# Sub-norms moved behind the softmax, and a shorter way from the router to the first expert product

### Which function is being tuned?

```python
def _rmsnorm(x, g):
    return x * rsqrt(mean(x * x, axis=-1) + EPS) * g
...
    oa = _diff_attention(qa, ka, va, lam, table, pos)       # 4 heads of 128
    oa = _rmsnorm(oa, subln) * (1.0 - lam_init)             # the sub-norm
    ...
    mix = concatenate([oa, ob], axis=-1)
    return mix @ w_out                                      # 1024 x 1024
...
def hier_moe(x, w_rg, b_rg, w_re, b_re, w_gate, w_up, w_down):   # 256 tokens, 16 experts in 4 groups
    g_prob = softmax(t @ w_rg + b_rg)
    g_val, g_idx = top_k(g_prob, 1)
    e_logits = (einsum('td,gde->tge', t, w_re) + b_re)[own group]
    e_val, e_idx = top_k(e_logits, 2)
    e_w = softmax(e_val)
    ...
        hg = silu(t @ w_gate[e]) * (t @ w_up[e])
        y = y + (hg * combine) @ w_down[e]
```

### Which lines change?

- Even mixer: the sub-norms of heads 0 and 1 go from step 22 to 25, that of head 2 from 25 to 26, that of head 3 stays in step 28; their squares have four buffers instead of two. The products `oa` 6 and 7 go from steps 22 and 23 to 24 and 25. The half products of `ob` 0 and 1 leave step 28; behind the loop stand 8 filler products, then chunks 0 and 1 of five tiles, chunk 2, chunk 3.
- Expert loads: the first pair's tiles are taken in the order of places 0 to 5 in the first layer and 0, 3, 1, 2, 4, 5 in the second (0, 3, 1, 4, 2, 5 before in both).
- Router products: in groups of two chunks between dense products.
- Expert entry: the first pair's one-hot is made from the ranks alone, without the overflow places; the banks are cleared ahead of the gather; the gather's first half is copied out while the second runs; the products for rows and slot weights go behind the first gate product; the number of pairs is read late. The second pair's loop body is taken out of the loop too. Three fillers go behind the second MLP's first sums.

```diff
-    HALF0 = {16 + n: n for n in range(8)}
-    SUBLN0 = {22: (0, 1), 25: (2,), 28: (3,)}
+    HALF0 = {n + (16 if n < 6 else 18): n for n in range(8)}
+    SUBLN0 = {25: (0, 1), 26: (2,), 28: (3,)}
+    SUBLN_BANK0 = {0: 0, 1: 1, 2: 2, 3: 5}
+    HIGH0 = {27: (0, 1), 28: (2,)}
-    EARLY0 = {n: b for n, b in enumerate((0, 1, 2, 3, 5))}
+    EARLY0 = {n: b for n, b in enumerate((3, 4, 0, 1, 2))}
...
-            for w in range(3):
-                for x in range(2):
-                    take_slot(3 * x + w)
-                    load_tile(3 * x + w, 3 * x + w)
+            for s in ((0, 1, 2, 3, 4, 5), (0, 3, 1, 2, 4, 5))[l]:
+                take_slot(s)
+                load_tile(s, s)
...
-            if s == 28:
-                half_product(("ob", 0), range(3), True, False)
-                half_product(("ob", 1), range(3), True, False)
...
-        for n in (2, 3, 4):
-            half_product(("ob", n), range(3), True, False)
+        keep_busy(take(("ob", 0)), 8)
+        for n in range(5):
+            half_product(("ob", n), range(2), True, False)
+        for n in range(5):
+            half_product(("ob", n), (2,), False, False)
         for n in range(5):
             half_product(("ob", n), (3,), False, True)
...
             sums(2 * l + 1)
+            if l:
+                keep_busy(psum[:, 2, :], 3)
...
-            if n == 7:
+            if n == 6:
                 pe.wait_ge(small_loaded, 48)
                 take(("logit", 0))
-                router_scores(0, range(4))
+                router_scores(0, (0, 1))
+            if n == 7:
+                router_scores(0, (2, 3))
...
+                if n == 7 and c == 0:
+                    router_scores(0, (4, 5))
...
-            router_scores(l, range(4, KC)).then_inc(psum_full, 1)
+            router_scores(l, range(4 if l else 6, KC)).then_inc(psum_full, 1)
...
+                    if first and c == 3:
+                        mm.then_inc(M["half"], 1)
...
-            take(("gather", l))
-            keep_busy(psum[:, 0, :], 7)
             got(("nat", l, 3))
-            pe.wait_ge(M["onehot"], 1)
-            gather()
-            o = take(("rows", l))
...
             pe.wait_ge(M["zeroed"], 1)
             for b in range(4):
                 pe.matmul(psum[:, 4 + b, :], yeh[:, 0:P], yeh[:, 0:512], start=True, stop=True).then_inc(M["pe"], 1)
-            pe.wait_ge(route_ready, l + 1)
-            pairs = pe.value_load(pairs_i[0:1, 0:1], min_val=EXPERTS // 2, max_val=PAIRS)
+            take(("gather", l))
+            keep_busy(psum[:, 0, :], 4)
+            pe.wait_ge(M["onehot"], 1)
+            gather(True)
+
+            def late_routing():
+
+                o = take(("rows", l))
...
+                    if first and g == 0:
+                        late_routing()
...
+            pair(0, (0, 3), 16, first=True)
+            pair(1, (6, 7), 16)
-            with pe.Fori(0, EXPERTS // 4 - 1) as i:
+            with pe.Fori(1, EXPERTS // 4 - 1) as i:
...
         for n in range(4):
+            if n == 2:
+                take(("logit", 1))
+                router_scores(1, (0, 1))
             if n == 3:
-                take(("logit", 1))
-                router_scores(1, range(4))
+                router_scores(1, (2, 3))
...
-            act.activation(sub_sq[:, h % 2, :], xn[:, h, :], ACT.Square).then_inc(subsq_ready, 1)
+            act.activation(sub_sq[:, (h + 2) % 4, :], xn[:, h, :], ACT.Square).then_inc(subsq_ready, 1)
...
-            gathered(1)
+            act.wait_ge(M["half"], 1)
+            act.activation(xe[:, 0:4, :], psum[:, 0, :].rearrange("p (c s) -> p c s", c=4), ACT.Copy).then_inc(M["xe_act"], 1)
+            act.wait_ge(M["pe"], 5)
...
+            link(v.tensor_tensor(early, rank[:, :, 0:2], const("pair0").unsqueeze(1).to_broadcast([P, 2, 2]), ALU.add))
+            link(v.scalar_tensor_tensor(out=early, in0=rank[:, :, 0:2], scalar=float(HALF), in1=early, op0=ALU.is_lt, op1=ALU.mult))
+            link(v.tensor_tensor(early_at, m16[:, :, :, 0:2], early.unsqueeze(1).to_broadcast([P, 2, 2, 2]), ALU.mult))
+            link(v.tensor_reduce(early_row.rearrange("p t k -> p k t"), early_at, AX.X, ALU.add))
+            link(v.scalar_tensor_tensor(out=eq4, in0=iota, scalar=1.0, in1=flat(early_row).unsqueeze(2).to_broadcast([P, 4, P]),
+                                        op0=ALU.add, op1=ALU.is_equal))
+            by_k = eq4.rearrange("p (t k) s -> p t k s", t=2)
+            v.tensor_tensor(oh, by_k[:, :, 0, :], by_k[:, :, 1, :], ALU.add).then_inc(M["onehot"], 1)
+            v.wait_ge(M["onehot"], 1)
...
-            link(compare(gp))
-            link(one_hots(gp))
+            link(v.tensor_scalar(gpw, gp, -float(P), None, ALU.add))
...
+            v.wait_ge(M["pe"], 5)
+            link(compare(gpw))
+            link(one_hots(gpw))
...
-            v.wait_ge(M["pe"], 1)
-            link(compare(gpw))
-            link(one_hots(gpw))
```

More of the change, by code:

```diff
@@ L67 @@
                   ("sinm", REAL), ("causal", 384), ("over", OVER), ("first64", EXPERTS), ("over64", EXPERTS),
-                  ("pairs", PAIRS), ("part", 1), ("last", 2), ("ones48", 48), ("sooner", 16), ("place", 8), ("thirds", 3),
+                  ("pairs", PAIRS), ("part", 1), ("last", 2), ("ones48", 48), ("sooner", 16), ("place", 8), ("pair0", 2), ("thirds", 3),
                   ("windows", PAIRS + 1)]:
@@ L143, in constants @@
     put("thirds", np.broadcast_to(HALF * np.arange(1, 4), (P, 3)))
+    put("pair0", np.broadcast_to(HALF * np.arange(2) + 1, (P, 2)))
     put("windows", np.broadcast_to(P * np.arange(PAIRS + 1), (P, PAIRS + 1)))
@@ L324, in plan_first_stage @@
             for h in SUBLN0.get(s, ()):
-                put(("subln", h), *((5,) if h == 0 else ()))
+                put(("subln", h), SUBLN_BANK0[h])
             if s in HALF0:
@@ L714, in program @@
     spare = cst[:, CONST["decay"][0]:CONST["decay"][0] + 8 * T0].rearrange("p (a b) -> p a b", a=8)
-    vT, head_rms, sub_sq, sub_rms = spare[:, 0:2, :], spare[:, 2:7, :], spare[:, 2:4, :], spare[:, 4:8, :]
+    vT, head_rms, sub_sq, sub_rms = spare[:, 0:2, :], spare[:, 2:7, :], spare[:, 0:4, :], spare[:, 4:8, :]
     onehot = pT[0:BUCKETS, 0, 0, :, :].rearrange("p a b -> p (a b)")
@@ L782, in program @@
     gpw = area(4, 2, 2)
+    early = area(4, 2, 2)
+    early_at = area(8, 2, 2, 2)
+    early_row = area(4, 2, 2)
     w128 = area(4, 2, 2)
@@ L862, in program @@
                 ("pe", "onehot", "xe_act", "xe_dve", "oht", "silu", "hidden", "turned", "y_high", "y_low", "zeroed",
-                 "chain"))
+                 "chain", "half"))
            for l in range(2)]
@@ L1262, in subln @@
             pe.wait_ge(subsq_ready, h + 1)
-            pe.matmul(o[:, 0:T0], const("ones"), sub_sq[:, h % 2, :], start=True, stop=True).then_inc(psum_full, 1)
+            pe.matmul(o[:, 0:T0], const("ones"), sub_sq[:, (h + 2) % 4, :], start=True, stop=True).then_inc(psum_full, 1)
         def half_product(key, chunks, first, last):
@@ L1603, in scatter, with gather @@
                 return mm
-            def gather():
+            def gather(first=False):
                 for c in range(KC):
@@ L1640, in experts, with pair @@
                 pe.matmul(psum[:, 4 + b, :], yeh[:, 0:P], yeh[:, 0:512], start=True, stop=True).then_inc(M["pe"], 1)
-            pe.wait_ge(route_ready, l + 1)
-            pairs = pe.value_load(pairs_i[0:1, 0:1], min_val=EXPERTS // 2, max_val=PAIRS)
-            def pair(p, gates, gate_loads):
+            take(("gather", l))
[4 more added lines that the diff above has]
+                o = take(("rows", l))
+                pe.wait_ge(rows_in, l + 1)
+                pe.matmul(o, const("ones"), dg[:, :, :, :].rearrange("p a b q -> p (a b q)"), start=True,
+                          stop=True).then_inc(psum_full, 1)
+                o = take(("slotw", l))
+                pe.wait_ge(slotw_in, l + 1)
+                for tt in range(2):
+                    for kk in range(2):
+                        mm = pe.matmul(o[:, 0:PAIRS], mdoh[:, 2 * tt + kk, :], cw[:, 2 * tt + kk, :],
+                                       start=(tt + kk == 0), stop=(tt + kk == 2))
+                mm.then_inc(psum_full, 1)
+            def pair(p, gates, gate_loads, first=False):
                 pe.wait_ge(M["xe_act"], p + 1)
@@ L1661, in pair @@
                 pe.wait_ge(M["hidden"], p + 1)
+                if first:
+                    got(("rows", l))
+                    got(("slotw", l))
                 for f in range(4):
@@ L1679, in experts @@
             pair(EXPERTS // 2 - 2, (0, 3), EXPERTS // 4 * 16)
+            pe.wait_ge(route_ready, l + 1)
+            pairs = pe.value_load(pairs_i[0:1, 0:1], min_val=EXPERTS // 2, max_val=PAIRS)
             with pe.Fori(EXPERTS // 2 - 1, pairs) as p:
@@ L1955, in _ @@
                 drain(("subln", h), sub_rms[:, h, :], lambda o: o[:, 0:T0], ACT.Sqrt, bias=eps[:, 0:1], scale=1.0 / P)
[L1956 to L1959, removed]
```

(38 more changed lines are left out.)

### What did one profiled run look like?

One profiled execution on the slowest core, in us unless ns is written; L12 is line 12 of the kernel. 1 busy time (PEld: TensorE's weight loads), 2 busy tenths in 40 slices (PEclk: granted clock), 3 DMA queues, 4 the chain that ended last, 5 costly groups with the idle time before them and its releaser, 6 DMA issues.

```text
span 1598.6 us, 25221 instructions
## 1 busy us (share of the span) xinstructions
PE 1507.7 (94%) x10010; PEld 1156.2 (72%) x10010; DVE 819.9 (51%) x1439; ACT 594.3 (37%) x1032; POOL 175.4 (11%) x171
## 2 busy tenths in 40 slices
PE   7998899998999999989999999899999999999997
PEld 6675899997679999988989844454676864444544
DVE  6877676677767656776557512112564542111213
ACT  4565444444664444534554211111333421111111
POOL 1000432243005322300000000000200000000000
PEclk9997999999999999999999999999999989999999
DMA  9041554544134545435421899999733189999993
GB/s 394 14 159 53 191 212 159 198 171 158 54 139 158 190 179 199 153 123 211 165 99 54 344 394 428 429 394 393 312 143 155 59 364 423 428 429 380 428 429 139
DMA packets 28761, 379.78 MB, mean 238 GB/s; under 512 B 3447, under 2 KB 4855, under 8 KB 5761
## 3 DMA queue, kind: packets, MB, share of 16 engines
q1 hardware_dynamic: 27312, 373.92, 58.3%
q0 software_dynamic: 928, 4.30, 0.8%
q10 hardware_dynamic: 432, 0.32, 0.1%
HBM read 377.45 MB, written 1.09 MB: 237 GB/s over the span
## 4 chain that ended last, share of the span: by engine, by line
PE 73%; DMA 11%; DVE 10%; ACT 3%; issue 2%; POOL 1%; SPq 0%; DVEq 0%; ACTq 0%; POOLq 0%
PE psum L1616 17%; PE psum L1140 12%; PE psum L1142 12%; PE psum L1141 12%; DMA ring<-w_expert_dram 11%; PE psum L1609 3%; PE psum L1168 2%; PE psum L1598 2%; DVE weight_low L2245 1%; PE psum L1509 1%; PE psum L1507 1%; PE psum L1508 1%; DVE x_low L2271 1%; PE psum L1437 1%; PE psum L1427 1%
## 5 line engine op out<-in xcount | busy, mean ns | idle before, releaser
L1140 PE MATMUL psum<-x_high,weight_low 128*128 128x256 f32 (+1 forms) x1184 | 349.9, 295 | 30.3 <-DVE weight_low L2245 14.9
L1142 PE MATMUL psum<-x_high,weight_high 128*128 128x256 f32 (+1 forms) x1184 | 339.6, 287 | 0.0
L1141 PE MATMUL psum<-x_low,weight_high 128*128 128x256 f32 (+1 forms) x1184 | 339.4, 287 | 0.0
L2245 DVE TENSOR_TENSOR weight_low<-ring,weight_high 128x1024 fp32r<-128x1024 f32 x196 | 254.9, 1309 | 120.3 <-ACT weight_high L1808 119.8
L1808 ACT ACTIVATE weight_high<-ring 128x1024 fp32r<-128x1024 f32 x196 | 205.3, 1054 | 160.3 <-PE psum L1142 132.1
L1140 PEld LDWEIGHTS psum<-x_high,weight_low 128*128 128x128 f32 x1184 | 226.4, 191 | 49.1 <-DVE weight_low L2245 17.9
L1141 PEld LDWEIGHTS psum<-x_low,weight_high 128*128 128x128 f32 x1184 | 226.4, 191 | 1.1 <-issue 0.7
L1142 PEld LDWEIGHTS psum<-x_high,weight_high 128*128 128x128 f32 x1184 | 226.8, 192 | 0.0
L1616 PE MATMUL psum<-ring,xn 128*64 128x512 f32 x832 | 187.6, 607 | 14.8 <-DMA ring<-w_expert_dram 14.5
L1616 PEld LDWEIGHTS psum<-ring,xn 128*64 128x64 f32 x832 | 66.1, 140 | 133.8 <-issue 133.8
L1140 PE MATMUL psum<-hidden_high,weight_low 128*128 128x272 f32 (+1 forms) x512 | 145.7, 285 | 1.3 <-DVE hidden_low L2467 1.3
(11 more groups left out here) (354 smaller groups left out, 2405.7 us busy)
## 6 DMA issues: line engine op xcount, KB each, us to landing
ring<-w_expert_dram SPq DMA_DIRECT2D x88, 2048.0 KB, 14.6
ring<-w_dense_dram SPq DMA_DIRECT2D x68, 2048.0 KB, 7.8
ahead_a<-w_expert_dram SPq DMA_DIRECT2D x10, 2048.0 KB, 15.3
arena<-w_expert_dram SPq DMA_DIRECT2D x10, 2048.0 KB, 19.6
arena<-scratch_dram POOLq DMA_DIRECT2D x1, 3328.0 KB, 13.1
constants_sb<-constants_dram SPq DMA_DIRECT2D x1, 1287.5 KB, 7.5
hT<-x_dram SPq DMA_DIRECT2D x1, 1088.0 KB, 5.2
constants_sb<-constants_dram SPq DMA_DIRECT2D x1, 1056.0 KB, 15.8
```

The lines of the kernel that those rows point to most:

```text
L1140: pe.matmul(o, wl[:, c % 4, cols], high, start=start, stop=False)
L1141: pe.matmul(o, wh[:, c % 4, cols], low, start=False, stop=False)
L1142: return pe.matmul(o, wh[:, c % 4, cols], high, start=False, stop=stop)
L2245: v.tensor_tensor(split_view(wl, (name, j), c), quarter_view((name, j), q), split_view(wh, (name, j), c).bitcast(F32), ALU.subtract).then_ ...
```

### How fast was the old version?

| | before |
|---|---|
| time, median of 3 runs | 1602.77 us (1600.77 to 1604.04) |
| the profiled execution's own time, and its span | 1600.47 us, 1598.6 us |
| busy: TensorE / weight load / VectorE / ScalarE | 1507.7 (94%) / 1156.2 (72%) / 819.9 (51%) / 594.3 (37%) us |
| mean granted TensorE clock | 0.979 |
| TensorE's waits for expert weights | 14.5 us in 8 waits, the longest 2.3 us |
| DMA | 379.78 MB, mean 238 GB/s; 429 GB/s at its fullest |
| chain that ended last, by engine | TensorE 73%, DMA 11%, VectorE 10%, ScalarE 3% |

### What did the forecast say?

TensorE was taken to bound the kernel, as the end of a chain, waiting for VectorE or running at the lower clock, with weight loads close behind the entries. 5 + 2 x (4 + 1) = 15 us gave 1588 us, range 1579 to 1598.

### Faster or slower?

The edit saved 0.77% of the run time.

The changed kernel took 1589.89 us (median of 5 runs, 1586.42 to 1598.0), the kernel before 1602.77 us (5 runs, 1600.77 to 1607.33). The ratio is 0.9923, with a 95% interval of 0.9897 to 0.995: 12.9 us less, and clear of the noise. The execution that was profiled is the fastest of the five (1586.42 us, span 1584.6 us), so single times in its trace are a little on the kind side.

What follows compares the result with a forecast made beforehand.

Steps and rivals of the forecast that it cites:

- 10 us in the two expert entries with their loads: Expert entries of both layers: 4 us per layer from the entry and 1 us per layer from the loads.
- 5 us and not the whole gap: Even mixer's end: later sub-norms and fill save 5 us of TensorE's wait, as VectorE keeps four norms of about 3 us.
- The other side that was named: Later sub-norms end the mixer 8 us later and loads return the entries' gain as waits: 1608 us; chance of slower 0.07.
- The reciprocals' cost: Even mixer: two sub-norm reciprocals, 1.85 us each, sit on VectorE ahead of the last softmax tiles; TensorE then waits 4.41 us.
- 4 us a layer, and 1 us a layer from the loads: Expert entries: clock and earlier routing, shorter one-hot and moved work save 4 us per layer; fewer weight waits save 1 us.
- Two us saved by taking work out of the entry: Expert entry: moving out banks' clearing, the row products' wait and half the copy saves about 2 us; row and slot products stay TensorE's.
- Router products in small groups keep the clock and start the routing 1.5 us earlier: Ahead of the expert entry: spreading router products should keep the clock, 0.66 before, and start VectorE's routing about 1.5 us earlier.
- near twice the rate of the gather's products: Expert entry: 16 transposes take 3.65 us, called near twice the rate of the gather's 32 products at full clock, 3.81 us.
- The shorter one-hot saves 1 us: Expert entry: the shorter one-hot saves about 1 us per layer.
- Loads can follow the earlier start: Expert loads: one tile less, about 4.9 us, stands behind the entry, so 1 us per layer of TensorE's 14.5 us waits goes.

### Why was the prediction right on the time and wrong in its parts?

The forecast was 1588 us (1579 to 1598), as 5 us in the even mixer and 10 us in the two expert entries with their loads. Measured were 1589.89 us, 12.9 us less than before. That the sum came out was luck: two misses of opposite sign cancelled, as the mixer gave 8 us and the entries 4 us.

**The main cause is the order of VectorE's work in the mixer's end.** With the mixer's edits alone the kernel took 1595.68 us against 1603.81 us, a ratio of 0.9953 (0.9937 to 0.9969). Before the change, two reciprocals of 1.85 us each with their products stood on VectorE ahead of the last softmax tile, whose results TensorE needs for its last product of attention weights and values (the last values product). With the sub-norms moved behind that tile, VectorE was done with it 8.9 us sooner, and the last values product started 9.1 us sooner, both counted from the same earlier product. With the sub-norms put back early and everything else as changed, that product started 10 us later again and the kernel took 1600.7 us in one run. This mechanism was foreseen, and its size was not.

**The step that failed in the mixer: "5 us and not the whole gap".** The forecast held back since four norms in a row, about 3 us each, would lengthen the tail. They do stand in a row now, yet the stretch from the last values product to the first MLP product took 22.4 us against 21.9 us. It stayed that short because the 8 fillers and the two moved products (the fill) were there: in the one run without them, with the late sub-norms kept, that stretch took 24.5 us with a clock of 0.55 between 150 and 160 us. So the late sub-norms made 6.1 us and the fill 2.5 us, 8.6 us in all for a term of 5. These are single executions: in one of the four that have all of the mixer's edits the clock fell between 130 and 150 us, and the mixer's end gained 5.5 us. The new order of the output products was not run by itself. The other side that was named, a mixer that ends 8 us later, did not come; its 1608 us does not add up either, since 1602.77 us and 8 us with the entries' gain lost would be 1611 us.

**The clock followed the waits, and the fill alone did not hold it.** With the fillers but with the sub-norms early, the granted clock was 0.50 and 0.67 in the two windows from 140 to 160 us; with the late sub-norms but without the fill 0.94 and 0.55; with both 1.00 and 1.00 in three executions and 0.78 and 1.00 in the fourth. What made the fourth differ stays open. The Trainium skill (TensorE: Matmul & The Clock Gate, section "HAM oscillation — how this bites in real kernels") tells of a matmul kernel that waits for its DMA operands again and again and is put back to half clock each time, and advises to restructure the loop so that the work between waits is contiguous. The trace agrees in direction, for waits on VectorE and ScalarE: TensorE waited 4.41 us before the change and the six records of a values product took 3.38 us; now they follow a wait of 1.26 us and take 1.73 us.

**The reciprocals' cost was read rightly.** One took 1.85 us where a plain product by a scalar over the same 128x272 elements took 0.36 us. The Trainium skill (VectorE: DVE Perf Modes, section "First, the fixed hardware budget") says that a reciprocal is an iterative divide with a repeat count of 8; the trace agrees in direction, with a factor of 5.1. Two of them with their products held VectorE for 5.4 us (138.34 to 143.70) ahead of the softmax tile.

**The step that failed in the entries: 4 us a layer, and 1 us a layer from the loads.** The kernel with the new entries and loads, and the mixer as before, took 1599.13 us against 1602.91 us: 3.8 us for both layers (1.8 to 6.1 by the interval), for a term of 10. By the means of eight traces the first layer kept 0.5 us and the second 2.6 us. The forecast's parts for a layer were 1.5, 1 and 2 us, which it added up to 4.

- "Two us saved by taking work out of the entry": from the gather to the first expert product passed 4.46 us instead of 7.44 us, but 2.0 us of these 3.0 us are the row and slot products, which now run between the first pair's gate and up products. The forecast said that they stay TensorE's and then did not subtract them; the net is 1 us.
- "Router products in small groups keep the clock and start the routing 1.5 us earlier": in the first layer they did not. The clock fell to 0.56 between 890 and 893 us, behind a wait of 1.51 us for ScalarE ahead of the last router products, and counted from the first retention output product the routing started as late as before (59.2 us in the mean of five traces, 59.0 us in three with the old entry). The 16 transposes thus stayed at 3.40 us; the forecast read their 3.65 us as near twice the rate of the gather's products, where it is near twice the time of one. In the second layer the routing did start 2.6 us earlier in the mean, counted from the last attention product, and one fall of the clock ahead of it was gone in all five traces. But the clock fell there later, to 0.55, and stretched the clearing of the banks and the fillers, so that the gather waited 2.0 us for TensorE after its one-hot was ready.
- "The shorter one-hot saves 1 us": on VectorE it did. From its reading of the router's sums to the finished one-hot passed 6.2 us instead of 7.3 us in both layers. But the gather waited for TensorE's clearing and 4 fillers, so from that reading to the gather passed 6.73 us instead of 7.49 us in the first layer, and 8.24 us instead of 7.48 us in the second.
- "Loads can follow the earlier start": they did come earlier (a DMA share of 0.37 in a stretch that had 0.01), but with the mixer's edits and the new load order, and the old entry, the ratio was 0.9959, no better than 0.9953 without the new load order. What the order is worth beside the new entry stays open: with the old one the changed kernel took 1591.16 us in one run, inside the range of the kernel's own runs.

### What carries over to other kernels?

Ahead of a stage's last dependent tile, look at what the in-order engine that feeds it does first: a few microseconds of work that nobody needs yet can cost twice, as here, once as a wait and once as the clock that falls in it. In these runs fillers helped only where the long waits were otherwise gone, and they were in the way where they ran at the lower clock. When work is moved off a critical path, count it again where it lands.

### What did the runs show of the hardware that was not expected?

The clock differs between executions in code that is the same. From one score product to the next (about 63.6 to 71.9 us) six of the eight profiled executions, those of the kernel before and of the changed one among them, took 8.3 us at a granted clock of 1.00. The one with the mixer's edits alone, which act only from 134 us on, took 9.9 us there, with a clock of 0.89 between 60 and 75 us, and so did the one without the fill. Marks of single executions have to be counted from a product that stands just ahead of the edit.

TensorE also lost its clock without a wait. Ahead of the second layer's entry in the kernel before, the profile shows it busy without a gap, with products of the attention's output up to 1272.66 us, router products of 1 and 20 columns up to 1276.15 us, and products of the output again; the granted clock fell behind the router products:

```profile
1270.00:1275.00 5.00, 5.00 (x47) 5.00 (x45) 2.61 (x6) 1.26 (x2) 0.00 (x0) 1.00 0.00 0
1275.00:1280.00 5.00, 5.00 (x32) 5.00 (x32) 0.00 (x0) 0.00 (x0) 0.00 (x0) 0.68 0.00 0
```

All three executions with these router products in one group of four chunks had this fall, and none of the five with groups of two chunks between the output products. In the changed kernel the clock fell behind the last group instead, to 0.77 between 1270 and 1275 us and 0.55 in the next 5 us, with TensorE busy for 4.65 and 4.29 us.
